# Four half projections change places around the scan units of a three-branch mixer layer

**Profiler page.** The page is one execution under the profiler, slowest core; times in us unless marked ns, Lnnn a source line. Parts: engine busy times, 40 slices in busy tenths (PEclk is TensorE's granted clock), DMA queues, the critical chain, the costliest instruction groups (busy, mean ns, idle before and its releaser), DMA issues. The chain is left out here.

```text
span 2956.0 us, 34676 instructions
## 1 busy us (share of the span) xinstructions
PE 2804.5 (95%) x14126; PEld 1531.7 (52%) x14126; DVE 1269.2 (43%) x1824; ACT 850.7 (29%) x1307; POOL 249.8 (8%) x365
## 2 busy tenths in 40 slices
PE   8999999999997999999999997998998999999978
PEld 4666865456544675865466544443454343433334
DVE  2363617578522263617578524896232010110145
ACT  1412114456420312214466421426012000100022
POOL 0000000001120000000001120720001000000030
PEclk9999999999998999999999998999998999999989
DMA  4111110101113111110101113131329999999951
GB/s 134 31 29 36 29 36 15 36 36 72 43 50 116 31 30 35 31 29 22 36 36 72 43 50 124 42 142 72 130 79 370 419 375 415 398 396 404 415 213 71
DMA packets 141182, 380.42 MB, mean 129 GB/s; under 512 B 10464, under 2 KB 82144, under 8 KB 116320
## 3 DMA queue, kind: packets, MB, share of 16 engines
q1 hardware_dynamic: 127056, 327.86, 29.9%
q0 software_dynamic: 6912, 25.17, 2.3%
q10 hardware_dynamic: 7056, 25.17, 2.1%
HBM read 327.83 MB, written 50.33 MB: 128 GB/s over the span
## 5 line engine op out<-in xcount | busy, mean ns | idle before, releaser
L2326 PE MATMUL ex_p<-arena,ex_xT 128*32 128x512 f32 (+2 forms) x1696 | 340.0, 597 | 9.9 <-DMA arena<-in_w 8.8
L2326 PEld LDWEIGHTS ex_p<-arena,ex_xT 128*32 128x32 f32 (+2 forms) x1696 | 121.5, 133 | 211.5 <-issue 210.0
L404 PE MATMUL v_gs_b<-v_hT,v_gs_w 128*128 128x512 f32 x512 | 226.2, 596 | 0.0
L404 PE MATMUL u_gs_b<-u_hT,u_gs_w 128*128 128x512 f32 x512 | 226.2, 596 | 0.0
L1545 PE MATMUL mx_p<-hT,arena 128*128 128x512 f32 x512 | 220.5, 592 | 0.5 <-DMA arena<-in_w_in 0.5
L2402 DVE TENSOR_TENSOR ex_h<-ex_p,ex_s 128x512 f32<-128x512 f32 x24 | 26.9, 1119 | 360.0 <-ACT ex_s L2380 360.0
L2349 PE MATMUL ex_py<-arena,ex_hT 128*32 128x512 f32 (+2 forms) x848 | 169.5, 594 | 0.8 <-ACT ex_hT L2386 0.8
L1545 PEld LDWEIGHTS mx_p<-hT,arena 128*128 128x128 f32 x512 | 97.1, 190 | 122.2 <-issue 121.5
L404 PEld LDWEIGHTS u_gs_b<-u_hT,u_gs_w 128*128 128x128 f32 x512 | 95.4, 190 | 114.0 <-issue 110.6
L404 PEld LDWEIGHTS v_gs_b<-v_hT,v_gs_w 128*128 128x128 f32 x512 | 95.4, 190 | 114.0 <-issue 110.6
L400 PE MATMUL v_gs_b<-v_gs_w,v_hT 128*128 128x128 f32 x1024 | 118.5, 276 | 0.0
(11 more groups left out here) (542 smaller groups left out, 4386.8 us busy)
## 6 DMA issues: line engine op xcount, KB each, us to landing
arena<-in_w SPq DMA_DIRECT2D x192, 1024.0 KB, 21.1
u_gs_w<-in_w_in SPq DMA_DIRECT2D x24, 512.0 KB, 4.1
v_gs_w<-in_w_in SPq DMA_DIRECT2D x24, 512.0 KB, 4.1
slot_results<-ex_y ACTq DMA_DIRECT2D x24, 512.0 KB, 8.3
arena<-x_layers SPq DMA_DIRECT2D x16, 512.0 KB, 5.5
arena<-in_w_in SPq DMA_DIRECT2D x16, 512.0 KB, 4.1
slot_results<-zero_row SPq DMA_DIRECT2D x1, 8192.0 KB
u_lf_x<-in_x SPq DMA_DIRECT2D x8, 512.0 KB, 9.1
```

The source lines that it names most:

```text
L404: last = nc.tensor.matmul(out[0:w, :], wt[:, n % SCAN_RING, k, 0:w], half(hT[:, k], f), start=(k == 0), stop=(k == KT - 1))
L2326: last = nc.tensor.matmul(ps[c:c + width, :], xT[:, b % 2, k, c:c + width], w13(n, j, k), start=(k == 0), stop=(k == KT - 1))
```

**Starting point.**

- time, median of 3 runs: 2964.14 us (2963.57 to 2964.76)
- the profiled execution: its own time, its span: 2957.97 us, 2956.0 us
- PE (TensorE matmul) busy: 2804.5 us, 95%
- PEld (TensorE weight load, overlaps PE) busy: 1531.7 us, 52%
- DVE (VectorE) busy: 1269.2 us, 43%
- ACT (ScalarE) busy: 850.7 us, 29%
- HBM traffic over the span: 128 GB/s

**Task.**

```python
for layer in range(DEPTH):                       # DEPTH = 2, x is 1 x 1024 x 1024
    h = rms_norm(x, norm_pre[layer])
    proj = h @ w_in[layer]                       # 15 slices, all of one normed input
    (gq, gk, gv, gg, gaf, gab, dq, dk, dv, dg, hq, hzf, hzb, hi, hg) = jnp.split(proj, offs, axis=-1)
    y_a = gla_branch(gq, gk, gv, gg, gaf, gab, ...)      # gated scan, both directions
    y_b = diff_branch(dq, dk, dv, dg, ...)               # attention, gated by silu(dg)
    y_c = hgrn_branch(hq, hzf, hzb, hi, hg, ...)         # gated scan, gated by silu(hg)
    y = jnp.concatenate([y_a, y_b, y_c], axis=-1) @ w_out[layer]
    x = x + rms_norm(y, norm_post[layer])

def hgrn_branch(q, z_f, z_b, i, g, lb, norm_w):
    ...                                          # gates: lg, k from z_f and z_b
    o = bidir_scan(split_heads(q, HGRN_HEADS), k_f, k_b, split_heads(i, HGRN_HEADS), lg_f, lg_b)
    o = rms_norm(o, norm_w)
    return merge_heads(o) * jax.nn.silu(g)

def chunked_gated_scan(q, k, v, log_g):          # S_t = diag(exp(log_g_t)) S_{t-1} + k_t^T v_t ; o_t = q_t S_t
    ...
```

**Patch.** In unit 0 the second half of `G1`, and in unit 1 the second half of `G3`, leave their place between the state sums and the outputs, and are projected after the unit's last norm sum, in front of the next unit's first scores. In unit 2 the first half of `g3` moves from behind the state sums to the place between the key transposes and the state sums; the second half stays behind them. ScalarE empties the banks in the new order.

```diff
-    at_end = ((halves("G0"), halves("q1", "G1")), (halves("q2"), halves("G3")), ((), halves("g3")))
+    at_end = ((halves("G0"), halves("q1") + [("G1", 0)]), (halves("q2"), [("G3", 0)]), ([("g3", 0)], [("g3", 1)]))
     after_out = ((halves("f1"), halves("b1")), (halves("f2", "b2"),), ((),))
+    after_norm = ([("G1", 1)], [("G3", 1)], [])
     banks = list(head)
     for u in range(NU):
-        for part in (*between[u], *at_end[u], *after_out[u]):
+        for part in (*between[u], *at_end[u], *after_out[u], after_norm[u]):
             banks += part
...
                 for b in after_out[u][vt]:
                     project(b)
                 norm_sum(pe, u, vt)
+            for b in after_norm[u]:
+                project(b)
...
                 if m < len(fin) - 1:
                     norm_root(act, u, vt)
+            for b in after_norm[u]:
+                evacuate(b)
```

**Outcome.** New time over old: 0.9941, so faster.

| | before | after |
|---|---|---|
| time, median of 4 runs each | 2963.86 us (2962.94 to 2964.76) | 2946.28 us (2942.64 to 2950.21) |
| the profiled execution: its own time, its span | 2957.97 us, 2956.0 us | 2950.21 us, 2948.2 us |
| ratio after / before | | 0.9941, 95% interval 0.9924 to 0.9958 |

The change makes the kernel 17.5 us faster by the ratio (12.4 to 22.5 us). The two spans differ by 7.8 us only: the profiled execution of before was 6 us quicker than its kernel's median, and that of after 4 us slower. So the totals of the two traces are no measure of the gain, and the stretches where the change acts are.

A forecast was written before the change was run, and what follows sets the result against it. TensorE was taken to bound the scans, so only its waits could be won: 3.9, 2.9 and 0.9 us for units 0, 1 and 2, 7.7 us a layer, 15.4 us for two, giving 2949 us, range 2945 to 2956 us.

The forecast's parts named there:

- unit 0 wins all of its waits: Behind unit 0: state updates end (230.05) before the G1 halves begin (230.56), outputs start a half earlier; about 3.9 us won.
- one half covers two waits: Behind unit 0: G1's second half covers the waits for next keys and first off-diagonal scores, half of 4.3 and 3.7 us.
- unit 1 pays 1.2 us back: Before unit 1's outputs: TensorE arrives at 397.4, updates end at 398.3; new wait about 1.2 of 4.1 us, 2.9 won.
- most of unit 2's wait comes back: Unit 2: half in front delays state sums and updates by 4.5 us; most of 2.44 us returns, 0.9 us won.
- the later weight loads do no harm: Behind the moved halves: held-back loads of g2 and A1 are needed some 20 us after their buffers come free.
- The way to the other side: Units 1 and 2: four removed halves return as 7.2 us waits, 28.8 against 20.8 us won; 2972 us; slower: chance 0.03.

**Why the prediction was right.**

The forecast was 2949 us, from a gain of 7.7 us in each of the two layers; measured were 2946.28 us, and the traces have 8.2 us a layer. It rests on three steps, one for each unit.

**Main cause.** TensorE, the bound of the scans, waited 10.4 us a layer for chains of VectorE and ScalarE, and the change puts projections that nothing right behind them needs into those waits: three halves in each layer, six in all (the title says four). In the trace after, the waits of 4.3 us for the next unit's keys, 3.7 us before the first off-diagonal scores and 2.4 us before the last state sums are gone, 2.7 us have come back in front of the outputs, and the scans of a layer are 8.2 us shorter, 16.5 us in both. The measured gain is 17.5 us (12.4 to 22.5), so what the scans won was kept behind them.

**That unit 0 wins all of its waits** was right. In the trace of before, the state updates in front of unit 0's outputs ended at 230.05 us, and the two `G1` halves began at 230.56:

```profile
223.90 6.15 DVE L743 SCALAR_TENSOR_TENSOR u_gs_S<-u_gs_S,u_gs_G,u_gs_p 32x64 f32<-32x64 f32 x20 [0.61 <-PE u_gs_p L495]
...
244.95 0.44 PE L511 MATMUL u_gs_p<-u_gs_A,u_gs_v 128*64 128x128 f32 x4
```

So one half fewer in front of the outputs costs nothing. 3.9 us were forecast (called half of the two totals, which would be 4.0; the two waits behind unit 0 are 2.2 and 1.7 us) and 4.0 measured. With the second half of `G1` alone moved the kernel was 10.1 us faster (6.5 to 13.9), and its trace has the same 4.0 us a layer.

**That one half covers two waits,** the one for the next unit's keys and the one before its first off-diagonal scores, was right too. The second wait is booked to "issue" in the profile and is a wait for the norm chain of VectorE and ScalarE. Because that chain starts at the last norm sum, and the half stands behind that sum, the chain runs under the half: the copy at its end was ready 2.7 us before TensorE needed it, where before TensorE waited 1.7 us for it.

**That unit 1 pays 1.2 us back,** because without the half TensorE reaches the outputs before the state updates end, was right: TensorE waits 1.19 us there for the states, and 3.0 us are won where 2.9 were forecast. With the second half of `G3` alone moved the kernel was 4.2 us faster (1.2 to 7.1), which shuts out the 8.3 us that both waits in full would have brought. That VectorE's chain sets the start of the outputs is shown by moving the other `G3` half as well: the outputs start at the same moment (93.18 us behind the unit's first off-diagonal scores, 93.17 without that move), TensorE waits 8.34 us, and the kernel takes 2965.16 us, as long as before the change.

**That most of unit 2's wait comes back** was right: of 2.44 us, 1.47 us return in front of the outputs. The half in front delayed the updates by 4.2 us where 4.5 were forecast, and 1.2 us were won where 0.9 were forecast. With the first half of `g3` alone moved the kernel was 5.0 us faster (2.4 to 8.0); its trace shows 2.4 us, the lower end of that. What the rest is stays open.

**That the later weight loads do no harm** was right. The weights for `g2` and `A1` are now asked for only behind the moved halves, and each time the next two loads in the queue come with them: from 290 to 300 us the core moved 211 GB/s after the change and 52 GB/s before. The load of `g2` is issued at 289.87 us and its first matmul runs at 313.17. No wait of TensorE between the scan steps is booked to a load in either trace.

**The way to the other side,** in which the state updates eat the halves in full (2972 us), did not come about, because the updates ended 6.2 us before unit 1's outputs and 5.7 us before unit 2's, against a half of 7.2 us. It was the right thing to be afraid of: with the other `G3` half moved too, the whole gain is lost.

**The size** was short by 1.1 us in the traces (16.5 against 15.4) and by 2 us in the times, where 15.4 us lies inside the interval.

**What to carry to other kernels.**

When a bound engine waits for another engine's chain, put work that is not needed soon right behind the instruction that starts the chain, and take it from a place where the engine that it waits for next has slack. Read that slack first, as the start of the waiting work less the end of the chain in front of it: here 14.9, 6.2 and 5.7 us in front of the three units' outputs, in the last of which the move also started the chain 4.2 us later, and a half of 7.2 us won 4.0, 3.0 and 1.2 us. What goes beyond the slack comes back as a wait, and a long one can cost more than its length: moving a second half of 7.2 us away from unit 1's outputs cost 10.0 and 10.2 us in the two layers.

**What the runs showed of the hardware.**

Behind a short wait TensorE's clock is sometimes lower and sometimes not. The same wait before the last state sums (2.44 to 2.45 us) stands in both layers of three kernels here: the kernel before, and the two with one half moved that follow. With the second half of `G1` alone moved, first layer:

```profile
521.56 5.47 PE L496 MATMUL u_gs_p<-u_gs_v,u_gs_km 128*128 128x128 f32 x32 [2.44 <-ACT u_gs_km L626]
```

and with the second half of `G3` alone moved, both layers:

```profile
521.35 5.47 PE L496 MATMUL u_gs_p<-u_gs_v,u_gs_km 128*128 128x128 f32 x32 [2.45 <-ACT u_gs_km L626]
...
1414.55 3.84 PE L496 MATMUL v_gs_p<-v_gs_v,v_gs_km 128*128 128x128 f32 x32 [2.44 <-ACT v_gs_km L626]
```

The same 32 matmuls took 5.47 us behind one wait and 3.84 us behind its twin. In the first of the two cases of 5.47 us the granted clock was half, which is 1.2 of 2.4 GHz (window, its length, PE busy, granted clock, DMA share, GB/s):

```profile
522.00:525.00 3.00, 3.00 (x16) 0.50 0.08 25
```

In the second layer of that kernel the 32 matmuls took 5.31 us, and in both layers of the kernel before 3.84 us. So a wait of 2.4 us was followed by 1.5 to 1.6 us of extra time in three cases of six and by none in the others; what decides is not shown. A wait of 8.34 us, in the kernel with both `G3` halves moved, was followed by 2.8 and 3.0 us of extra time in its two layers. The Trainium skill ("TensorE: Matmul & The Clock Gate", Part 1) has these two levels, the lower one for an array that has been idle, and says that the point at which the clock rises varies from run to run of one kernel. These traces agree on the levels; what varies in them is whether the clock falls behind a wait, with 5.47 and 3.84 us for the same work. For reading times it means that one profiled execution of this kernel is uncertain by several us (2942.64 to 2950.21 us after the change), while the length of a stretch of the scans at full clock repeats within 0.02 us.
